# Plain fp32 products for two 128-position slices of the x tiles, residue rows in four loads, earlier gate logits, and a turned row ahead of two weight tiles

## The chip, the cores and the metric

The kernel runs on 8 cores of one Trainium2 chip. Each core has a matrix engine (TensorE, PE in the rows; its weight loads are PEld), a vector engine (VectorE, DVE), a scalar engine (ScalarE, ACT), GpSimd (POOL), and SyncE (SP), which here issues nearly all DMA transfers. The metric is the time of the slowest core in microseconds (us) for one execution. The kernel before takes 423.48 us, the median of 3 runs (423.42 to 424.12).

## The reference

One hybrid decoder block on x of 1024 positions by 1024 features, all in float32:

```python
h = rmsnorm(x, norm1_g)
aq, ak, av, gq, gk, gv, gr, glr, ga, gb = split(h @ w_in)      # 9744 columns
attn_out = dilated_attention_mixer(rope(aq), rope(ak), av)       # 3 window/dilation groups, 4 heads each
log_a = log_sigmoid(glr @ w_gate_lr + b_gate) / 16               # decay of each key channel
o_gla = rmsnorm(gla_chunked(gq, gk, gv, log_a)) * silu(gr)       # gated linear attention, 4 heads
x = x + (sigmoid(ga)*(attn_out @ w_branch_a) + sigmoid(gb)*(o_gla @ w_branch_b)) @ w_out
h2 = rmsnorm(x, norm2_g)
g, u = split(h2 @ w_ffn_in)                                      # 2 x 2816 columns
x = x + (silu(g) * u) @ w_ffn_down
return rmsnorm(x, norm_f_g)
```

## The kernel before, in words

**Tiling.** Each core computes 128 of the 1024 output positions. It forms the queries of those positions, the attention keys and values that they need (positions are called near, residue and tail by the window group that uses them), the linear-attention scores of its queries against all 1024 positions, and then the feed-forward part for its 128 rows. Values of the linear attention and of the first attention group are not formed for each position: scores are multiplied with the x tiles first, and the result, a row of features per query, with the value weights.

**Weights.** Weights and x come as units of 128 by 1024 numbers (512 KB), in the order of `unit_plan` (L79). SyncE loads unit n into a raw buffer (`load_unit`, L456, DMA at L474), as soon as TensorE has finished the unit that had the buffer before. ScalarE writes a rounded copy of the kind fp32r (L1226, `round_until`), VectorE subtracts it from the raw one and leaves the low part in the raw buffer (L1600, `split_until`). A product of two float32 matrices is then three products of such halves: high with low, high with high, low with high. ScalarE and VectorE work through the units in fixed order, some units ahead of TensorE, and their other work is written between the calls by hand. All engines run such lists written by hand and meet at semaphores. `multiplied` counts the units that TensorE has finished.

**Start.** The residue rows of x (x3t, 1 MB) come in two loads of 512 KB (L478), each followed by two units of k1. ScalarE scales and rounds eight feature slices into h3_hi (L1295), VectorE forms h3_lo (L1678), TensorE multiplies (`first_keys`, L723). Unit 0 is rounded half by ScalarE (L1232) and half by VectorE (L1683).

**Gate.** `near_keys` (L846) forms keys for near positions: for each feature slice k six products by four heads (`head_keys`, L850), then tail keys (`tail_keys`, L856). Between them stand other steps, by a table of feature slices. After slice 4 comes `fold_low_rank` (L822). ScalarE copies its result twice (L1369, L1371), VectorE subtracts (L1772, `split_low_rank`), and `gate_logits` (L906) multiplies it with the gate weights of a head. ScalarE's `soft_gate` (L1379) reads these logits, VectorE scans them (L1852 and following, `log_decays` and `differences`) and later reads the keys (L1777). `round_gate` (L1362) and `split_gate` (L1764) prepare the gate weights of a head, which GpSimd loads.

**x tiles.** For each of eight c a unit of x holds all 1024 positions by 128 features. `near_times_x(c)` (L1044) multiplies five slices of near positions with the banded attention probabilities, 64 or 32 query columns in each of 4 heads; `scores_times_x(c)` (L1079) multiplies eight slices with the linear-attention scores, 128 to 32 columns by 4 heads; `near_values` (L1056) is plain fp32 already; `times_values` (L1092) multiplies with the value weights. The probabilities and scores are rounded by ScalarE (L1458, L1411) and split by VectorE: `split_near` (L1807) and `split_own` (L1931).

**Middle.** After w_out, ScalarE and VectorE square, scale and turn the new rows in two halves (`square_half`, `round_half`; `gained_half`, `split_half`, L2020). The second half is released behind the weights of unit in1 up to MIDDLE_AHEAD = 4 further ones. The first feed-forward unit is closed by VectorE's L2083, and TensorE turns its result at L666.

Of the kernel before, what the change touches and what calls it, by code (L numbers as in the profile page):

```python
# [30 lines left out]
P = 128  # L31
# [166 lines left out]

def pieces(first, width):

    out = []
    while width:
        n = min(width, HALF - first % HALF)
        out.append((first, n))
        first, width = first + n, width - n
    return out


def block_program(nc):
# [26 lines left out]
    with ExitStack() as ctx:  # L236
# [22 lines left out]
        near_hi = sb("near_hi", 64, [P, HEADS, BAND], F32R)  # L259
        near_lo = sb("near_lo", 72, [P, HEADS, BAND], F32R)  # L260
        mask0 = sb("mask0", 153, [P, BAND])
        k_tail = sb("k_tail", 194, [P, HEADS * HD])
        at_hi = sb("at_hi", 128, [P, HEADS, KC, P], F32R)
        at_lo = sb("at_lo", 144, [P, HEADS, KC, P], F32R)
# [120 lines left out]
        x3_loaded = [sem(f"x3_loaded{j}") for j in range(2)]  # L385
        first_half_rounded = sem("first_half_rounded")
# [68 lines left out]
        def _(sp):  # L455
# [140 lines left out]
        def _(pe):  # L596
# [110 lines left out]
            def first_keys():  # L707

                flat = banks(2, HEADS * SUB // HALF)
                for j in range(4):  # L710
                    n = FIRST["k1"] + j
                    w_hi, w_lo = halves(n, 2)
                    for a, x, ready, count in ((w_hi, h3_hi, rounded, n + 1), (w_hi, h3_lo, h3_ready, 2 * j + 2),
# [3 lines left out]
                        for kk in range(2):  # L717
                            k = 2 * j + kk
                            if k == 1:
                                pe.wait_ge(first_half_rounded, 1)  # L720
# [125 lines left out]
            def near_keys(by_feature, by_head):  # L846
# [13 lines left out]
                for j in range(4):  # L860
# [49 lines left out]
            def outputs_and_low_rank():  # L910
# [5 lines left out]
                       5: lambda: gate_logits(0)}, {1: lambda: gate_logits(1)})  # L916
# [110 lines left out]

            def near_times_x(c):
# [37 lines left out]
            def scores_times_x(c):  # L1066
# [9 lines left out]
                for t in range(KC):  # L1076
                    q = max(0, 32 * (t - 4))
                    for a, s in ((x_hi, at_lo), (x_hi, at_hi), (x_lo, at_hi)):
                        mm = pe.matmul(dst[:, :, q:P], a[:, t, :], s[:, :, t, q:P],  # L1079
                                       start=(t == 0 and s is at_lo), stop=(t == KC - 1 and a is x_lo),  # L1080
                                       skip_group_check=True)
# [132 lines left out]
        def _(act):  # L1214
            sent = [0]

            def round_until(n):

                while sent[0] <= min(n, UNITS - 1):
# [9 lines left out]
            def round_first_half():  # L1229

                act.wait_ge(loaded[0], 16)
# [1007 lines left out]
```

## Time and profile before

| core 1, the slowest | |
|---|---|
| median of 3 runs | 423.48 us |
| profiled execution, its own time | 423.92 us |
| its span, first to last instruction | 422.28 us |
| TensorE busy | 410.5 us, 97% |
| weight loads of TensorE | 345.4 us, 82% |
| VectorE busy | 332.9 us, 79% |
| ScalarE busy | 284.8 us, 67% |
| DMA, mean over the span | 234 GB/s from HBM |
| spans of all cores | 419.6 to 422.3 us |

The span runs from the first to the last instruction of a core; 1.64 us of the execution lie outside. Busy shares say how much an engine worked, not what bounds the end. For that the rows further down show, for each place of the change, which engine waits for which. A timeline row stands for one or several equal instructions in a row; an "idle before" in brackets names the last thing waited for. "issue" is time in which the profile shows no release.

### The profile page before, as it was taken

What the parts mean: (1) busy time and instruction counts of PE and PEld (TensorE: products, weight loads), DVE (VectorE), ACT (ScalarE), POOL (GpSimd) and SP (SyncE); (2) the same over time, 40 slices, a digit from 0 to 9 for tenths busy, and PEclk for the clock granted to TensorE, in tenths of its full rate; (3) what the DMA queues carried; (4) which work ended last, traced back from release to release, by engine and by line L of the source; (5) the groups of instructions that cost most, each with busy time, mean ns of one, the idle gap of its engine ahead of it and who ended that gap; (6) DMA issues with size and microseconds to landing.
All of it is one profiled execution on the core that took longest, in us unless ns stands there. A gap on an engine that the chain in (4) does not pass through costs nothing.

```text
span 422.3 us, 5907 instructions; the slowest of 8 cores (419.6 to 422.3 us)
## 1 busy us (share of the span) xinstructions
PE 410.5 (97%) x2190; PEld 345.4 (82%) x2190; DVE 332.9 (79%) x466; ACT 284.8 (67%) x409; POOL 28.0 (7%) x40
## 2 busy tenths in 40 slices
PE   7999999999999999999999999999999999999994
PEld 5978998886777878888889889998887788888883
DVE  1769798899789889978845685626999998999875
ACT  2755768888649758468944565636677977886854
POOL 1340000000023022100000020000000000000001
PEclk9999999999999999999999999999999999999998
DMA  7999998883030013527999999644999999999951
GB/s 180 306 337 330 327 310 258 287 260 75 2 112 8 2 48 152 200 76 266 329 289 277 343 300 360 192 123 143 301 329 324 339 307 329 323 334 335 318 203 50
DMA packets 27739, 99.05 MB, mean 235 GB/s; under 512 B 3424, under 2 KB 3552, under 8 KB 27712
## 3 DMA queue, kind: packets, MB, share of 16 engines
q1 hardware_dynamic: 26928, 96.62, 71.3%
q0 software_dynamic: 784, 2.07, 1.9%
q8 instruction: 17, 0.28, 0.3%
q14 instruction: 10, 0.08, 0.1%
HBM read 98.15 MB, written 0.52 MB: 234 GB/s over the span
## 4 chain that ended last, share of the span: by engine, by line
PE 87%; DVE 6%; DMA 3%; ACT 2%; issue 1%; SPq 1%; ACTq 0%; DVEq 0%
PE ps L655 13%; PE ps L609 10%; PE ps L611 10%; PE ps L610 10%; PE ps L1079 9%; PE ps L850 5%; DVE wbuf L1600 3%; PE ps L1044 3%; DMA raw<-wstream 3%; PE ps L1092 2%; PE ps L666 2%; PE ps L1195 2%; PE ps L1197 2%; PE ps L1196 2%; PE ps L632 2%; PE ps L1056 2%
## 5 line engine op out<-in xcount | busy, mean ns | idle before, releaser
L1600 DVE TENSOR_TENSOR wbuf<-raw,wbuf 128x1024 fp32r<-128x1024 f32 x166 | 198.2, 1242 | 27.7 <-ACT wbuf L1226 26.8
L1226 ACT ACTIVATE wbuf<-raw 128x1024 fp32r<-128x1024 f32 x165 | 163.9, 1055 | 16.0 <-PE ps L1079 5.3
L609 PE MATMUL ps<-wbuf,h_hi 128*128 128x512 f32 x168 | 66.2, 394 | 0.5 <-DVE h_lo L2020 0.4
L611 PE MATMUL ps<-wbuf,h_lo 128*128 128x512 f32 x168 | 65.5, 390 | 0.0
L610 PE MATMUL ps<-wbuf,h_hi 128*128 128x512 f32 x168 | 65.4, 390 | 0.0
L609 PEld LDWEIGHTS ps<-wbuf,h_hi 128*128 128x128 f32 x168 | 31.6, 188 | 7.5 <-DVE h_lo L2020 1.3
L611 PEld LDWEIGHTS ps<-wbuf,h_lo 128*128 128x128 f32 x168 | 31.5, 188 | 6.7
L610 PEld LDWEIGHTS ps<-wbuf,h_hi 128*128 128x128 f32 x168 | 31.6, 188 | 6.1
L655 PE MATMUL ps<-ht_hi,wbuf 128*128 128x512 f32 x128 | 34.4, 391 | 0.0
L1079 PE MATMUL ps<-at_hi,wbuf 128*128 128x512 f32 (+3 forms) x128 | 34.1, 356 | 0.0
L655 PEld LDWEIGHTS ps<-ht_hi,wbuf 128*128 128x128 f32 x128 | 24.0, 188 | 5.3
L1996 DVE SCALAR_TENSOR_TENSOR ah_lo<-ps,vecs,ah_hi 128x512 fp32r<-128x512 f32 x8 | 6.0, 751 | 25.9 <-ACT ah_hi L1501 25.9
L1079 PEld LDWEIGHTS ps<-at_hi,wbuf 128*128 128x128 f32 x128 | 22.8, 188 | 3.3
L1079 PE MATMUL ps<-at_lo,wbuf 128*128 128x512 f32 (+1 forms) x64 | 22.4, 351 | 0.0
L1501 ACT ACTIVATE ah_hi<-ps,vecs 128x512 fp32r<-128x512 f32 x8 | 5.5, 687 | 24.4 <-PE ps L1079 24.4
L655 PE MATMUL ps<-ht_lo,wbuf 128*128 128x512 f32 x64 | 20.9, 408 | 0.9 <-issue 0.9
L850 PE MATMUL ps<-ht_hi,wbuf 128*128 128x512 f32 x64 | 19.8, 390 | 0.0
L1558 ACT ACTIVATE silu_g<-ps,stats 128x256 f32<-128x256 f32 x11 | 5.2, 475 | 17.7 <-PE ps L611 17.6
L1195 PE MATMUL ps<-wbuf,hid_hi 128*128 128x512 f32 x40 | 16.4, 411 | 0.0
L1197 PE MATMUL ps<-wbuf,hid_lo 128*128 128x512 f32 x40 | 15.7, 392 | 0.0
L1196 PE MATMUL ps<-wbuf,hid_hi 128*128 128x512 f32 x40 | 15.7, 391 | 0.0
L850 PEld LDWEIGHTS ps<-ht_hi,wbuf 128*128 128x128 f32 x64 | 12.0, 188 | 3.0 <-issue 0.5
(298 smaller groups left out, 770.9 us busy)
## 6 DMA issues: line engine op xcount, KB each, us to landing
raw<-wstream SPq DMA_DIRECT2D x158, 512.0 KB, 11.1
xt_raw<-xt SPq DMA_DIRECT2D x8, 512.0 KB, 12.6
raw<-xblk SPq DMA_DIRECT2D x8, 512.0 KB, 12.9
v_raw<-wv SPq DMA_DIRECT2D x4, 512.0 KB, 11.6
x_raw<-x3t SPq DMA_DIRECT2D x2, 512.0 KB, 8.9
rope<-c_rope POOLq DMA_DIRECT2D x1, 640.0 KB, 4.6
x<-xown SPq DMA_DIRECT2D x1, 512.0 KB, 12.9
gain_sb<-gain SPq DMA_DIRECT2D x1, 512.0 KB, 14.9
```

The costliest lines, as they stand in the source:

```text
L609: pe.matmul(dst, x_hi[:, k, :], w_lo[:, kk, :], start=first, stop=False)
L610: pe.matmul(dst, x_hi[:, k, :], w_hi[:, kk, :], start=False, stop=False)
L611: mm = pe.matmul(dst, x_lo[:, k, :], w_hi[:, kk, :], start=False, stop=last)
L655: mm = pe.matmul(flat[:, at:at + m], a[:, kk, cols], x(k, at - h * width, m), start=at // HALF not in opened, stop=(k == KC - 1 and a is w ...
L850: mm = pe.matmul(bank(3 + h), a[:, kk, h * HD:(h + 1) * HD], x[:, k, NEAR0:TAIL0], start=(k == 0 and x is ht_lo), stop=(k == KC - 1 and a ...
L1044: mm = pe.matmul(dst[:, :, q], a[:, NEAR0 // P + j, :], s[:, :, of], start=(j == order[0] and s is near_lo), stop=(j == order[-1] and a is ...
L1079: mm = pe.matmul(dst[:, :, q:P], a[:, t, :], s[:, :, t, q:P], start=(t == 0 and s is at_lo), stop=(t == KC - 1 and a is x_lo), skip_group_ ...
L1195: pe.matmul(bank(4 + half), x_hi, w_lo[:, kk, :], start=first, stop=False)
L1196: pe.matmul(bank(4 + half), x_hi, w_hi[:, kk, :], start=False, stop=False)
L1197: mm = pe.matmul(bank(4 + half), x_lo, w_hi[:, kk, :], start=False, stop=last)
L1226: act.activation(rounded_or_low[WHI[u]][:, :], raw[RAW[u]][:, :], ACT.Copy).then_inc(rounded, 1)
L1600: dve.tensor_tensor(rounded_or_low[RAW[u]][:, :], raw[RAW[u]][:, :], rounded_or_low[WHI[u]][:, :].bitcast(F32), ALU.subtract).then_inc(spl ...
```

## The change

Four edits.

1. In each x tile, slices 0 and 4 of `near_times_x` and slice 7 of `scores_times_x` (each with 128 moving columns) are multiplied once in plain fp32 instead of three times in halves. For that, ScalarE copies slice 3 of the tile, positions 384 to 511, to `x_copy` before it rounds, and from the fifth tile waits there for the product of the tile four before. The last slice, positions 896 to 1023, stays raw, since rounding and splitting take 896 of 1024 columns. ScalarE writes the matching probabilities and scores in plain form, and VectorE leaves them out of `split_near` (five operations to three) and `split_own` (four to three a head).
2. The residue rows come in four loads of 256 KB, each ahead of one unit. ScalarE rounds all of unit 0.
3. `gate_logits(0)` comes behind slice 5, head 2, six products earlier. ScalarE takes `soft_gate(0)` ahead of `round_gate(1)`, VectorE `log_decays(0)` ahead of `split_gate(1)`.
4. In the middle, the second half of the turned row comes ahead of one weight split on VectorE, and on ScalarE ahead of the rounding of two units, while one unit is rounded before its square.

TensorE's row at the gate, before (wbuf are weight buffers, ht the near rows, glr_t the low-rank gate input):

```order
L850 MATMUL ps<-ht_lo,wbuf_93 128x512
L850 MATMUL ps<-ht_hi,wbuf_93 128x512
L850 MATMUL ps<-ht_hi,wbuf_104 128x512
L850 MATMUL ps<-ht_lo,wbuf_93 128x512
L850 MATMUL ps<-ht_hi,wbuf_93 128x512
L850 MATMUL ps<-ht_hi,wbuf_104 128x512
L856 MATMUL ps<-wbuf_93,ht_lo 128x512
L856 MATMUL ps<-wbuf_93,ht_hi 128x512
L856 MATMUL ps<-wbuf_104,ht_hi 128x512
L906 MATMUL ps<-glr_t,gate_parts 128x512 x2
L856 MATMUL ps<-wbuf_94,ht_lo 128x512
L856 MATMUL ps<-wbuf_94,ht_hi 128x512
```

And after:

```order
L854 MATMUL ps<-ht_lo,wbuf_93 128x512
L854 MATMUL ps<-ht_hi,wbuf_93 128x512
L854 MATMUL ps<-ht_hi,wbuf_104 128x512
L912 MATMUL ps<-glr_t,gate_parts 128x512 x2
L854 MATMUL ps<-ht_lo,wbuf_93 128x512
L854 MATMUL ps<-ht_hi,wbuf_93 128x512
L854 MATMUL ps<-ht_hi,wbuf_104 128x512
L860 MATMUL ps<-wbuf_93,ht_lo 128x512
L860 MATMUL ps<-wbuf_93,ht_hi 128x512
L860 MATMUL ps<-wbuf_104,ht_hi 128x512
L860 MATMUL ps<-wbuf_94,ht_lo 128x512
L860 MATMUL ps<-wbuf_94,ht_hi 128x512
```

The two products that form the first gate logits (L906, now L912) stand six rows earlier, in front of the last head's products of slice 5 and its tail keys; the rest keeps its order.

TensorE's row at the start of the first x tile, before (near_hi, near_lo: probabilities; wbuf_129 and wbuf_104: the tile's halves; raw_64: the tile as loaded):

```order
L1044 MATMUL ps<-near_lo,wbuf_129 128x4x64
L1044 MATMUL ps<-near_hi,wbuf_129 128x4x64
L1044 MATMUL ps<-near_hi,wbuf_104 128x4x64
L1044 MATMUL ps<-near_lo,wbuf_129 128x4x32
L1044 MATMUL ps<-near_hi,wbuf_129 128x4x32
L1044 MATMUL ps<-near_hi,wbuf_104 128x4x32
L1044 MATMUL ps<-near_lo,wbuf_129 128x4x64
L1044 MATMUL ps<-near_hi,wbuf_129 128x4x64
L1044 MATMUL ps<-near_hi,wbuf_104 128x4x64
L1044 MATMUL ps<-near_lo,wbuf_129 128x4x32
L1044 MATMUL ps<-near_hi,wbuf_129 128x4x32
L1044 MATMUL ps<-near_hi,wbuf_104 128x4x32
```

And after:

```order
L1058 MATMUL ps<-near_lo,wbuf_129 128x4x64
L1058 MATMUL ps<-near_hi,wbuf_129 128x4x64
L1058 MATMUL ps<-near_hi,wbuf_104 128x4x64
L1054 MATMUL ps<-near_plain,x_copy 128x4x32
L1058 MATMUL ps<-near_lo,wbuf_129 128x4x64
L1058 MATMUL ps<-near_hi,wbuf_129 128x4x64
L1058 MATMUL ps<-near_hi,wbuf_104 128x4x64
L1054 MATMUL ps<-near_plain,raw_64 128x4x32
L1058 MATMUL ps<-near_lo,wbuf_129 128x4x64
L1058 MATMUL ps<-near_hi,wbuf_129 128x4x64
L1058 MATMUL ps<-near_hi,wbuf_104 128x4x64
L1093 MATMUL ps<-at_lo,wbuf_129 128x512
```

Three products of 128 columns (128x4x32) became one, twice in near_times_x; the scores' products (L1079, now L1093) follow four rows sooner.

VectorE's row in the middle, from the fourth unit before the second turned half to the first gated hidden, before:

```order
L1600 TENSOR_TENSOR wbuf_103<-raw_63,wbuf_93 128x1024
L1600 TENSOR_TENSOR wbuf_120<-raw_80,wbuf_131 128x1024
L1600 TENSOR_TENSOR wbuf_121<-raw_81,wbuf_132 128x1024
L1600 TENSOR_TENSOR wbuf_122<-raw_82,wbuf_94 128x1024
L2020 TENSOR_TENSOR h_lo<-ps,h_hi 128x512
L2070 TENSOR_TENSOR stats<-stats 128x1
L2075 RECIPROCAL stats<-stats 128x1
L1600 TENSOR_TENSOR wbuf_123<-raw_83,wbuf_95 128x1024
L1600 TENSOR_TENSOR wbuf_124<-raw_84,wbuf_96 128x1024
L1600 TENSOR_TENSOR wbuf_125<-raw_85,wbuf_128 128x1024
L1600 TENSOR_TENSOR wbuf_104<-raw_64,wbuf_130 128x1024
L2083 SCALAR_TENSOR_TENSOR hidden_229<-ps,stats,silu_g_227 128x256
```

And after:

```order
L1619 TENSOR_TENSOR wbuf_103<-raw_63,wbuf_93 128x1024
L1619 TENSOR_TENSOR wbuf_120<-raw_80,wbuf_131 128x1024
L1619 TENSOR_TENSOR wbuf_121<-raw_81,wbuf_132 128x1024
L2034 TENSOR_TENSOR h_lo<-ps,h_hi 128x512
L1619 TENSOR_TENSOR wbuf_122<-raw_82,wbuf_94 128x1024
L2085 TENSOR_TENSOR stats<-stats 128x1
L2090 RECIPROCAL stats<-stats 128x1
L1619 TENSOR_TENSOR wbuf_123<-raw_83,wbuf_95 128x1024
L1619 TENSOR_TENSOR wbuf_124<-raw_84,wbuf_96 128x1024
L1619 TENSOR_TENSOR wbuf_125<-raw_85,wbuf_128 128x1024
L1619 TENSOR_TENSOR wbuf_104<-raw_64,wbuf_130 128x1024
L2098 SCALAR_TENSOR_TENSOR hidden_232<-ps,stats,silu_g_230 128x256
```

The split of wbuf_122 moved from before to behind the second h_lo; the same operations stand ahead of the first gated hidden (L2083, now L2098).

The diff, cut to its core:

```diff
@@ sync
-            for j in range(2):
-                sp.dma_start(x3_raw[:, 4 * j:4 * j + 4, :], x3t[:, 4 * j:4 * j + 4, :]).then_inc(x3_loaded[j], 16)
-                load_unit(2 * j)
-                load_unit(2 * j + 1)
+            for j in range(4):
+                sp.dma_start(x3_raw[:, 2 * j:2 * j + 2, :], x3t[:, 2 * j:2 * j + 2, :]).then_inc(x3_loaded[j], 16)
+                load_unit(j)
@@ near_keys
+                                if (k, h) == (5, 2):
+                                    gate_logits(0)
...
-                       5: lambda: gate_logits(0)}, {1: lambda: gate_logits(1)})
+                       }, {1: lambda: gate_logits(1)})
@@ near_times_x
+                    if j in (0, NEAR_T - 1):
+                        pe.matmul(dst[:, :, q], x_copy[:, c % 4, :] if j == 0 else last_tokens(n), near_plain[:, :, of], start=False, stop=False,
+                                  skip_group_check=True)
+                        continue
@@ scores_times_x
-                for t in range(KC):
+                for t in range(KC - 1):
...
+                mm = pe.matmul(dst[:, :, P - 32:P], last_tokens(n), at_plain[:, :, KC - 1, P - 32:P], start=False,
+                               stop=True, skip_group_check=True)
@@ round_until (ScalarE)
-                    act.activation(rounded_or_low[WHI[u]][:, :], raw[RAW[u]][:, :], ACT.Copy).then_inc(rounded, 1)
+                    if PLAN[u][0] == "x":
+                        c = PLAN[u][1]
+                        if c >= 4:
+                            act.wait_ge(y_done, c - 3)
+                        act.activation(x_copy[:, c % 4, :], raw[RAW[u]][:, NEAR0:NEAR0 + P], ACT.Copy)
+                    act.activation(rounded_or_low[WHI[u]][:, 0:in_halves(u)], raw[RAW[u]][:, 0:in_halves(u)], ACT.Copy)\
+                        .then_inc(rounded, 1)
@@ ScalarE, start and gate
-                if k == 1:
-                    round_first_half()
-                elif k % 2:
+                if k % 2:
                     round_until(k // 2)
...
+            soft_gate(0)
             round_gate(1)
-            soft_gate(0)
@@ ScalarE, middle
             round_half(0, h2_hi, h2_turned, h2_rounded)
+            round_until(FIRST["in0"] + MIDDLE_AHEAD)
             square_half(1, x2_ready, ss2, row_squared)
+            round_until(FIRST["in0"] + 1 + MIDDLE_AHEAD)
+            round_half(1, h2_hi, h2_turned, h2_rounded)
             round_until(FIRST["in1"] + 1 + MIDDLE_AHEAD)
-            round_half(1, h2_hi, h2_turned, h2_rounded)
@@ VectorE
-                for j in range(NEAR_T):
+                for j in range(1, NEAR_T - 1):
...
-                for t in range(4):
+                for t in range(3):
...
+            log_decays(0)
             split_gate(1)
-            log_decays(0)
...
+            split_until(FIRST["in1"] + MIDDLE_AHEAD - 2)
+            split_half(1, h2_lo, h2_hi, h2_rounded, h2_ready)
             split_until(FIRST["in1"] + MIDDLE_AHEAD - 1)
-            split_half(1, h2_lo, h2_hi, h2_rounded, h2_ready)
```

## Rows read from the trace of the kernel before

**Rows 1.** The spans of two cores; columns: us, mean granted TensorE clock.

```profile
core 1: 422.3 us, clock 0.996
core 2: 421.4 us, clock 0.996
```

**Rows 2.** TensorE's waits, core 1; columns: releaser, us in total, times, longest.

```profile
PE ps L723 <- ACT wbuf L1232: 1.6, 1, 1.6
PE ps L723 <- ACT wbuf L1226: 0.6, 1, 0.6
PE ps L609 <- DVE h_lo L2020: 0.4, 1, 0.4
```

**Rows 3.** The chain in order of time, core 1, x tiles; start us, us.

```profile
218.17 4.57 PE ps L1079 x24
222.74 0.94 PE ps L1056 x8
223.68 1.43 PE ps L1092 x12
225.12 1.75 PE ps L1044 x15
```

**Rows 4.** The chain in order of time, core 1, near keys.

```profile
110.02 1.82 PE ps L675 x4
...
120.86 0.45 PE ps L906 x2
```

**Rows 5.** Timeline of core 1, the start; start us, us, idle before.

```profile
16.09 1.06 ACT L1226 ACTIVATE wbuf<-raw 128x1024 fp32r<-128x1024 f32 x1 [1.45 <-DMA raw<-wstream]
...
18.80 1.04 ACT L1226 ACTIVATE wbuf<-raw 128x1024 fp32r<-128x1024 f32 x1
...
23.67 0.50 PE L632 MATMUL ps<-wbuf,h_hi 128*128 128x512 f32 x1 [0.45 <-DVE wbuf L1600]
```

**Rows 6.** Busy time by engine and, last, DMA share and GB/s, core 1.

```profile
13.00:14.00 1.00, 1.00 (x11) 1.00 (x10) 0.74 (x1) 0.28 (x1) 0.00 (x0) 1.00 1.06 324
```

**Rows 7.** Timeline of TensorE on core 2, two places.

```profile
66.45 0.50 PE L632 MATMUL ps<-wbuf,h_hi 128*128 128x512 f32 x1 [0.58 <-DVE wbuf L1600]
...
128.47 0.70 PE L655 MATMUL ps<-ht_lo,wbuf 128*128 128x512 f32 x2
```

**Rows 8.** Timeline of ScalarE on core 2.

```profile
59.73 1.06 ACT L1226 ACTIVATE wbuf<-raw 128x1024 fp32r<-128x1024 f32 x1 [2.03 <-DMA raw<-wstream]
```

**Rows 9.** Timeline of TensorE on core 1, the gate.

```profile
119.33 0.39 PE L850 MATMUL ps<-ht_lo,wbuf 128*128 128x512 f32 x1
...
129.47 0.70 PE L655 MATMUL ps<-ht_lo,wbuf 128*128 128x512 f32 x2 [0.90 <-issue]
```

**Rows 10.** Timeline of VectorE on core 1, the gate.

```profile
119.19 1.23 DVE L1772 TENSOR_TENSOR glr_t<-ps,glr_t 64x1024 fp32r<-64x1024 f32 x1
...
128.68 2.48 DVE L1777 TENSOR_TENSOR k<-ps,rstd_b 128x512 f32<-128x512 f32 x4
```

**Rows 11.** Timeline of ScalarE on core 1, the gate.

```profile
122.62 0.31 ACT L1362 ACTIVATE gate_parts<-gate_raw 128x128 fp32r<-128x128 f32 x1 [3.45 <-DMA gate_raw<-wgate]
122.83 1.10 ACT L1379 ACTIVATE soft<-ps,vecs 128x1024 f32<-128x1024 f32 x1
```

**Rows 12.** Timeline of VectorE on core 1, the last decays.

```profile
163.82 1.79 DVE L1807 SCALAR_TENSOR_TENSOR near_lo<-ps,stats,near_hi 128x128 fp32r<-128x128 f32 x5 [0.84 <-ACT near_hi L1458]
...
175.36 0.67 DVE L1892 TENSOR_TENSOR k_mid<-ps,k_mid 128x512 f32<-128x512 f32 x1
```

**Rows 13.** Timeline of TensorE on core 1, the last decays.

```profile
176.13 1.13 PE L961 MATMUL ps<-q_far,k_end 128*128 128x128 f32 x8 [0.25 <-issue]
```

**Rows 14.** Timeline of VectorE on core 1, the middle.

```profile
333.65 0.47 DVE L2083 SCALAR_TENSOR_TENSOR hidden<-ps,stats,silu_g 128x256 f32<-128x256 f32 x1
```

**Rows 15.** Timeline of TensorE on core 1, the middle.

```profile
334.18 0.44 PE L666 MATMUL ps<-ident,hidden 128*128 128x128 f32 x2
```

**Rows 16.** Timeline of ScalarE on core 1, late feed-forward.

```profile
403.50 1.06 ACT L1226 ACTIVATE wbuf<-raw 128x1024 fp32r<-128x1024 f32 x1 [0.88 <-DMA raw<-wstream]
```

More of the change, by code:

```diff
@@ L196, with in_halves @@
 W_INDEX = {n: i for i, n in enumerate(WSTREAM)}
+def in_halves(n):
+    return UNIT - P if PLAN[n][0] == "x" else UNIT
 def pieces(first, width):
@@ L263, in block_program @@
         at_hi = sb("at_hi", 128, [P, HEADS, KC, P], F32R)
+        at_plain = sb("at_plain", 128, [P, HEADS, KC, P])
         at_lo = sb("at_lo", 144, [P, HEADS, KC, P], F32R)
@@ L384, in block_program @@
         rounded, split, multiplied = (sem(n) for n in ("rounded", "split", "multiplied"))
-        x3_loaded = [sem(f"x3_loaded{j}") for j in range(2)]
-        first_half_rounded = sem("first_half_rounded")
+        x3_loaded = [sem(f"x3_loaded{j}") for j in range(4)]
         gain1_loaded = sem("gain1_loaded")
@@ L1025, in _, with last_tokens @@
             own("ga1", 3)
+            def last_tokens(n):
+                return raw[RAW[n]][:, UNIT - P:UNIT]
             def near_times_x(c):
@@ L1075, in scores_times_x @@
                 dst = bank(2 + c % 2).rearrange("p (h q) -> p h q", h=HEADS)
-                for t in range(KC):
+                for t in range(KC - 1):
                     q = max(0, 32 * (t - 4))
                     for a, s in ((x_hi, at_lo), (x_hi, at_hi), (x_lo, at_hi)):
-                        mm = pe.matmul(dst[:, :, q:P], a[:, t, :], s[:, :, t, q:P],
-                                       start=(t == 0 and s is at_lo), stop=(t == KC - 1 and a is x_lo),
-                                       skip_group_check=True)
+                        pe.matmul(dst[:, :, q:P], a[:, t, :], s[:, :, t, q:P], start=(t == 0 and s is at_lo), stop=False,
+                                  skip_group_check=True)
+                mm = pe.matmul(dst[:, :, P - 32:P], last_tokens(n), at_plain[:, :, KC - 1, P - 32:P], start=False,
+                               stop=True, skip_group_check=True)
                 mm.then_inc(multiplied, 1)
@@ L1225, in round_until @@
                     act.wait_ge(loaded[u % LANDINGS], 16 * (u // LANDINGS + 1))
-                    act.activation(rounded_or_low[WHI[u]][:, :], raw[RAW[u]][:, :], ACT.Copy).then_inc(rounded, 1)
+                    if PLAN[u][0] == "x":
[5 more added lines that the diff above has]
+                        .then_inc(rounded, 1)
                     sent[0] += 1
-            def round_first_half():
-                act.wait_ge(loaded[0], 16)
-                act.activation(rounded_or_low[WHI[0]][:, 0:HALF], raw[RAW[0]][:, 0:HALF], ACT.Copy).then_inc(rounded, 1)
-                sent[0] = 1
             def ahead(name, lead=AHEAD):
@@ L1599, in split_until @@
                     dve.wait_ge(rounded, u + 1)
-                    dve.tensor_tensor(rounded_or_low[RAW[u]][:, :], raw[RAW[u]][:, :],
-                                      rounded_or_low[WHI[u]][:, :].bitcast(F32), ALU.subtract).then_inc(split, 1)
+                    cols = slice(0, in_halves(u))
+                    dve.tensor_tensor(rounded_or_low[RAW[u]][:, cols], raw[RAW[u]][:, cols],
+                                      rounded_or_low[WHI[u]][:, cols].bitcast(F32), ALU.subtract).then_inc(split, 1)
                     sent[0] += 1
@@ L1680, in _ @@
                                          ALU.mult, ALU.subtract).then_inc(h3_ready, 1)
-                if k == 1:
-                    dve.wait_ge(loaded[0], 16)
-                    dve.tensor_copy(rounded_or_low[WHI[0]][:, HALF:UNIT], raw[RAW[0]][:, HALF:UNIT])\
-                        .then_inc(first_half_rounded, 1)
-                    dve.wait_ge(first_half_rounded, 1)
                 if k % 2:
```

13 lines of the change are left out of this document (8 added, 5 removed).

## The prediction

> **What bounds the kernel now.** I read the cores first, then TensorE's waits, then the chain of waits in two stretches, then the timelines around each place that the change touches. The spans differ by under 3 us, and core 1 is the longest, core 2 0.9 shorter [rows 1]. The reader is to see in the waits how little TensorE stands idle on core 1: 1.6 us before its first product, 0.6 for a weight unit at the start, 0.4 at the middle [rows 2], and a few pieces named below. Beyond those the core computes without a break, so only three things can shorten it: fewer or shorter matmuls, an earlier start, or one of these small waits. The chain through a period of the x tiles shows TensorE alone: the loop over the eight c has no wait of another engine in it [rows 3].
>
> **Plain products.** What goes: in each of eight x tiles three sites of three rounded products with 128 moving columns become one plain product each, 24 sites. A rounded one: L1044's fifteen take 1.75 us [rows 3]. Nine of them have 256 columns, and the twelve of L1092, all of 256 columns, take 1.43, 0.119 each [rows 3]; (1.75 − 9 × 0.119) / 6 = 0.113 for one with 128. Three are 0.34. A plain one: the four of L1056 have 128 columns, stand in the trace as eight instructions and take 0.94, so 0.235 each [rows 3]. A site saves 0.34 − 0.235 = 0.105, and 24 save **2.5 us**. Its bounds: at best the plain product takes two of the smallest slots seen (0.223, saving 2.7 in all). At worst it behaves like the wide plain product: L675's two, with 512 columns, take 1.82, 0.91 each, against 0.45 for L906's two rounded ones, 0.225 each [rows 4], four to one. A quarter of 0.91 would again be 0.23 for 128 columns; but if the ratio of four held at 128 columns too, one would take 0.45 and the 24 would cost 2.7 us more. I take the value of L1056, since its operands have just this size and kind.
> The Trainium skill, page "FP8 and Floating Point Precision", section "TensorE Precision Notes", has true FP32 as four passes through the array. By that rule, with each pass as long as a rounded product of 128 columns, the change would lose there; it is the slower rival below. The row of the 512-column product agrees with four passes, and the row of L1056 does not charge a whole slot for each at 128 columns.
> What lies beside it: ScalarE copies one slice more for each x tile and rounds 896 columns instead of 1024; VectorE subtracts 896. Neither stands on the chain there [rows 3], so that is nothing. ScalarE's new wait, for the product with the tile four before, asks for something some 26 us (three periods of 8.7) older than the tile's own use. A copy that came late would hold ScalarE's roundings queued behind it and then TensorE; nothing in the chain is near that.
>
> **Residue rows in four loads.** On core 1 unit 2 lands just before ScalarE takes it up at 16.09, and TensorE starts on v1 at 23.67 after a wait for VectorE [rows 5]; between stand ScalarE's roundings and squares in one row. Ahead of unit 2 stood two residue loads (1 MB) and two units; now three quarters of the rows (768 KB). At 324 GB/s [rows 6] 256 KB are **0.8 us**. Unit 3 has as many bytes ahead of it as before, but ScalarE takes it up at 18.80 without a wait [rows 5]; I take it to have landed 0.8 earlier than that, so that the 0.8 goes through. The first product comes earlier too (unit 0 has 256 KB less ahead of it), less 0.4 for rounding the unit in one piece of about 1.05 us instead of half a unit in 0.63; that only fills TensorE's wait. Bounds: nothing (smaller loads move fewer bytes a microsecond, or issuing two more eats it) to 0.8; I take 0.8 on core 1. On core 2 it is otherwise: ScalarE waited 2.03 for a weight unit until 59.73, and TensorE then 0.58 at 66.45 [rows 7, 8]. These transfers come no sooner for a faster start, so the gain is swallowed there: 0 on core 2, if that late transfer comes again.
> The Trainium skill, page "DMA: Bandwidth & Descriptors", section "Bandwidth", has as its rule to batch transfers to at least 1 MiB for three quarters of the peak, which speaks against halving 512 KB loads. The trace here moves over 300 GB/s with 512 KB loads; by the rule the start would gain less than the sum says, which the first rival prices.
>
> **First gate logits two heads up.** The two products of L906 move ahead of six of 0.227 us. Their new slot on core 1 is 119.33 [rows 9]. They need VectorE's L1772, which runs from 119.19 to 120.42 [rows 10] and itself follows ScalarE's copy, so it isn't earlier. TensorE would stand from 119.33 to about 120.52 (0.1 for the handover): **1.19 us** lost on every core, as the same two steps stand in the same distance on all of them. Queued behind it is all of TensorE's row. What it gives back: ScalarE takes the first soft gate after about 121.1 instead of 122.83, where it had waited 3.45 for a gate load [rows 11], and VectorE's scans and L1777 follow some 1.1 earlier than 128.68 [rows 10], even with the gate split now behind the first decays. TensorE's idle 0.90 at 129.47 [rows 9] goes, since TensorE itself arrives later. Net +0.3 us on core 1. Core 2 has no idle there: its L655 starts at 128.47 right behind the one before [rows 7]. It pays the whole 1.19. Bounds: 0 (if L1772 came before the slot) to 1.3.
>
> **Smaller splits.** split_near (five operations in 1.79 us [rows 12]) loses two, and split_own one in four. At 176.13 TensorE waits 0.25 for VectorE's L1892, which ends at 176.03 [rows 12, 13], in a row of VectorE's without a gap from the split on. Two fewer, 0.7 at 0.36 each, are more than the wait: it goes, with its refill **0.3 to 0.4 us**; next is TensorE itself. I take 0.35.
>
> **Turned row ahead of the tiles.** One weight split of 1.2 us moves from before to behind the second half of the turned row (L2020), which removes TensorE's 0.42 [rows 2]. But the first gated hidden (L2083) stands behind the same operations in another order: VectorE ends it at 334.12, and TensorE's L666 starts on it at 334.18 [rows 14, 15]. TensorE gets there 0.5 sooner and waits there instead. Gain **0.1**, bounds 0 and 0.5.
>
> **To the end.** In the feed-forward part the weights arrive little ahead of their use: ScalarE waits 0.88 for a unit at 403.50 [rows 16]. Transfers are issued when TensorE frees a buffer, so they move with it; if they did not, at most that 0.9 would be lost.
>
> **The sum.** Core 1: 422.3 − 2.5 − 0.8 + 0.3 − 0.35 − 0.1 = 418.9. Core 2: 421.4 − 2.5 + 1.2 − 0.35 − 0.1 = 419.7 with its late transfer, 418.9 without. The slowest core is thus core 2 or level with core 1; I take 419.3. The profiled run's own time was 423.92 with a span of 422.28, 1.64 outside, and 0.44 above the median of the runs shown. 419.3 + 1.64 − 0.44 = **420.5 us**, own range 420.0 to 421.3.
>
> **Rivals.**
> The start gives nothing anywhere: smaller loads, or later transfers as on core 2, swallow it. For it: ScalarE's 2.03 us wait on core 2 [rows 8]; against: on core 1 no such wait shows in TensorE's list [rows 2]. Core 1 419.7, core 2 419.7: 420.9.
> The gate's stall is not there, because L1772 comes in time or TensorE's queue hides it. For it: only that the products moved by a mere 1.36 us; against: both rows [rows 9, 10]. The idle of 0.90 on core 1 would then be given back for its own sake. Core 1 417.8, core 2 418.5: 419.7.
> The plain product costs what three rounded ones cost. For it: nothing but that raw operands may load more slowly into the array; against: L1056 [rows 3]. Core 2 then 422.2: 423.4, no change to be told.
> Slower: a plain product takes a rounded slot for each of four passes, 0.45 instead of 0.34, at all 24 sites. From three slots on the term stops being a gain, and with core 2's stall of 1.19 the whole kernel is slower by more than can be told from no change from about 3.4. For it: the ratio in [rows 4]; against: L1056. 422.2 + 2.7 = 424.9, so 426.1.
>
> **How the numbers follow.** Forecast 0.56, no start gain 0.20, no stall 0.10, three slots 0.07, four slots 0.04, the rest 0.03, spread. The time is the likeliest's, 420.5. The range from 419.3 to 422.2 takes in the first three cases, a tile term down to half of its size, and the unknown of which core ends last. A measurement of this kernel can tell 0.2%, 0.85 us, from no change. Faster than 422.6: 0.90; within: 0.06; slower: 0.04.
>
> **What would show it.** Plain products with 128 columns: two instructions each, 0.235 per product, L1044's nine rounded and two plain ones 1.54 per tile instead of 1.75. TensorE on v1 at about 22.9 on core 1. An idle of 1.2 us before the first gate logits near 119, none before L655 at 129, none at 176, and one at L666 by 333 in place of the one at L2020. The forecast is wrong if the plain products take over 0.3 each, if the logits start without a wait, or if the slowest core is one whose transfers came late by more than 1 us.

## The result, and the profile after

The changed kernel takes 422.43 us, the median of 22 runs (420.86 to 425.57); the kernel before, timed beside it, 423.77. The ratio is 0.9969, with a 95% interval of 0.9956 to 0.9982: some 1.3 us faster. In some executions the cores of one die run at a lower clock and end some per cent later; the ratios leave these executions out, and "the mean core" below is the mean span of all cores that ran at their normal clock. The forecast was 420.5 us, with a range up to 422.2. It had the sign right and more than doubled the gain.

The spans of the profiled execution of the changed kernel (us and mean granted clock):

```profile
core 0: 418.9 us, clock 0.996
core 1: 418.8 us, clock 0.996
core 2: 417.9 us, clock 0.999
...
core 5: 419.4 us, clock 0.997
```

The slowest core ends at 419.4, which is the 419.3 of the forecast. But this execution took 421.16 us, 1.27 below the median of its kernel. That is the first lesson of this result: one profiled execution stood 0.44 above its median before and 1.27 below it after, and what lies between them is not the gain.

TensorE's waits on core 5 of the changed kernel (releaser, us in total, times, longest), which answer to [rows 2]:

```profile
PE ps L727 <- ACT wbuf L1246: 1.5, 2, 0.8
...
PE ps L912 <- DVE glr_t L1786: 1.1, 1, 1.1
PE ps L672 <- DVE hidden L2098: 0.6, 1, 0.6
PE ps L638 <- DVE wbuf L1619: 0.5, 1, 0.5
```

The wait for the second turned half (L2020 before) is gone, and one of 0.6 stands at the turn of the first gated hidden. The first gate logits (L912) wait 1.1 us, as they do on all eight cores, where the forecast had 1.19. No wait stands at the last decays.

The chain of one x-tile period on the same core (start us, us, what), beside [rows 3]:

```profile
217.29 4.30 PE ps L1093 x21
221.59 0.22 PE ps L1095 x2
221.82 0.89 PE ps L1070 x8
222.71 1.44 PE ps L1107 x12
224.15 0.36 PE ps L1058 x3
224.51 0.22 PE ps L1054 x2
224.73 0.35 PE ps L1058 x3
225.08 0.22 PE ps L1054 x2
225.30 0.35 PE ps L1058 x3
225.65 4.30 PE ps L1093 x21
```

A period is 225.65 − 217.29 = 8.36 us. Before, its four rows add up to 4.57 + 0.94 + 1.43 + 1.75 = 8.69 [rows 3]. A plain product takes 0.22 (two instructions), not the 0.235 of the forecast. near_times_x takes 1.50 instead of 1.75, the scores 4.52 instead of 4.57, and the plain near_values 0.89 instead of 0.94, now that they follow a plain product. From the first product of near_times_x to the end of the tile loop each of the eight cores is 2.9 us shorter, where the forecast had 2.5. Up to the turn of the last hidden rows in the feed-forward part each core keeps that gain to within 0.2 us.

The gate, the last decays and the middle in the changed kernel, core 5, TensorE's timeline (start us, us; in brackets the idle before):

```profile
120.59 0.70 PE L912 MATMUL ps<-glr_t,gate_parts 128*128 128x512 f32 x2 [1.07 <-DVE glr_t L1786]
...
129.77 0.61 PE L661 MATMUL ps<-ht_lo,wbuf 128*128 128x512 f32 x2
...
175.95 1.05 PE L967 MATMUL ps<-q_far,k_end 128*128 128x128 f32 x8
...
331.00 0.44 PE L672 MATMUL ps<-ident,hidden 128*128 128x128 f32 x2 [0.60 <-DVE hidden L2098]
```

VectorE's timeline for the gate on the same core:

```profile
119.21 1.23 DVE L1786 TENSOR_TENSOR glr_t<-ps,glr_t 64x1024 fp32r<-64x1024 f32 x1
...
122.53 2.34 DVE L1866 TENSOR_TENSOR_SCAN b_cum<-restart,soft 128x512 f32<-128x512 f32 x2 [0.83 <-ACT soft L1392]
```

and ScalarE's:

```profile
121.38 1.12 ACT L1392 ACTIVATE soft<-ps,vecs 128x1024 f32<-128x1024 f32 x1 [2.20 <-PE ps L912]
```

TensorE stands for 1.07 us at the logits, since VectorE ends the low half at 120.44. ScalarE then takes the soft gate at 121.38, and TensorE arrives at L661 (L655 before) without a wait. Compare [rows 9 to 11].

At 175.95, the last decays, no wait is left [rows 13]. In the middle TensorE now waits 0.60 for the gated hidden [rows 15].

At the start, core 1 does what the forecast said of it: TensorE reaches v1 (the weight units behind k1) at 22.56 instead of 23.67, where 22.9 was forecast. But ScalarE takes up unit 3 behind a wait for its load, where it had none before at 18.80 [rows 5]:

```profile
17.95 1.06 ACT L1246 ACTIVATE wbuf<-raw 128x1024 fp32r<-128x1024 f32 x1 [1.11 <-DMA raw<-wstream]
```

And core 1 is not the typical core. In the profile before, its unit 2 landed at 16.06, the latest of the eight cores; the mean of 56 cores with two loads of residue rows is 14.56. Over all profiled cores with 12 warm-ups, v1 is reached at 22.63 with four loads (24 cores) and at 22.56 with two (56 cores), so the start gained nothing.

### The profile page after: what moved, and what is told of

Read it like the earlier page. It is cut to its first block, busy times and chain, and to the rows that moved or that the text cites. A ratio compares the mean times of both kernels' runs of the same rounds, so it can differ in the third digit from the quotient of the medians.

```text
span 419.4 us, 5862 instructions; the slowest of 8 cores (417.8 to 419.4 us)
## 1 busy us (share of the span) xinstructions
PE 408.0 (97%) x2166; PEld 343.3 (82%) x2166; DVE 330.2 (79%) x459; ACT 286.5 (68%) x417; POOL 27.7 (7%) x40
## 4 chain that ended last, share of the span: by engine, by line
PE 84%; DVE 7%; ACT 3%; DMA 3%; SPq 1%; issue 1%; ACTq 0%; DVEq 0%
PE ps L661 13%; PE ps L615 10%; PE ps L617 9%; PE ps L616 9%; PE ps L1093 8%; DVE wbuf L1619 5%; PE ps L854 4%; DMA raw<-wstream 3%; PE ps L1107 2%; PE ps L672 2%; PE ps L1210 2%; PE ps L1212 2%; PE ps L1211 2%; PE ps L1058 2%; PE ps L638 2%; PE ps L640 2%
## 5 line engine op out<-in xcount | busy, mean ns | idle before, releaser
L1619 DVE TENSOR_TENSOR wbuf<-raw,wbuf 128x1024 fp32r<-128x1024 f32 (+1 forms) x166 | 197.4, 1236 | 30.7 <-ACT wbuf L1246 30.0
L1246 ACT ACTIVATE wbuf<-raw 128x1024 fp32r<-128x1024 f32 (+1 forms) x166 | 164.8, 1049 | 17.8 <-DMA raw<-wstream 8.6
L661 PE MATMUL ps<-ht_hi,wbuf 128*128 128x512 f32 x128 | 34.4, 391 | 0.0
L1093 PE MATMUL ps<-at_hi,wbuf 128*128 128x512 f32 (+2 forms) x112 | 31.7, 367 | 0.0
L661 PEld LDWEIGHTS ps<-ht_hi,wbuf 128*128 128x128 f32 x128 | 24.0, 188 | 5.3
L1093 PEld LDWEIGHTS ps<-at_hi,wbuf 128*128 128x128 f32 x112 | 20.4, 188 | 3.2
L1517 ACT ACTIVATE ah_hi<-ps,vecs 128x512 fp32r<-128x512 f32 x8 | 5.5, 687 | 22.8 <-PE ps L1095 22.8
L661 PE MATMUL ps<-ht_lo,wbuf 128*128 128x512 f32 x64 | 20.9, 407 | 0.0
L1093 PE MATMUL ps<-at_lo,wbuf 128*128 128x512 f32 (+2 forms) x56 | 20.6, 367 | 0.0
```

What stands on the lines that cost most here:

```text
L661: mm = pe.matmul(flat[:, at:at + m], a[:, kk, cols], x(k, at - h * width, m), start=at // HALF not in opened, stop=(k == KC - 1 and a is w ...
L1093: pe.matmul(dst[:, :, q:P], a[:, t, :], s[:, :, t, q:P], start=(t == 0 and s is at_lo), stop=False, skip_group_check=True)
L1246: act.activation(rounded_or_low[WHI[u]][:, 0:in_halves(u)], raw[RAW[u]][:, 0:in_halves(u)], ACT.Copy)\
L1619: dve.tensor_tensor(rounded_or_low[RAW[u]][:, cols], raw[RAW[u]][:, cols], rounded_or_low[WHI[u]][:, cols].bitcast(F32), ALU.subtract).the ...
```

## The experiments

Each ratio is one of times against the kernel before, timed on the same chip, with its 95% interval. Where few executions enter a ratio, the mean core is the sharper number. For the kernel before it is 420.3 us (212 core spans; 420.3 and 420.2 in two more timings), with a standard deviation of 0.9.

**One edit at a time.** The edits are those of the diff above, each put alone into the kernel before.

Edit 1, the plain products and the shorter splits:

```diff
+                    if j in (0, NEAR_T - 1):
+                        pe.matmul(dst[:, :, q], x_copy[:, c % 4, :] if j == 0 else last_tokens(n), near_plain[:, :, of], start=False, stop=False,
```

> The kernel before with edit 1 alone (plain products, the shorter splits). Theory A, each edit keeps its own price and the rest of the forecast was missed at the start and the gate: the tile stretch 2.9 us shorter, the wait at the last decays gone (0.45), so every core 3.3 us shorter and the time at 0.992 of before, some 420.3 us. Rival B, the gain of the tiles is partly lost to the slowest core (disturbances at the start that differ from run to run): every core 3.3 shorter, but the time only 1.5 to 2.5 us shorter. Rival C, the gain needs the other edits: under 1.5 us.

Measured: 0.9925 (0.9909 to 0.9942), 419.98 us, mean core 416.95 against 420.3. So this edit alone is 3.3 us faster, more than twice what the whole change brings. The mean core and the time move alike, which is theory A and not B or C. Its TensorE waits on core 1:

```profile
PE ps L617 <- DVE h_lo L2047: 0.4, 1, 0.4
PE ps L674 <- DVE x2g L2086: 0.2, 1, 0.2
PE ps L731 <- ACT wbuf L1255: 0.2, 1, 0.2
```

There is no wait at a gate, and the one at the second turned half is still there.

Edit 2, the residue rows in four loads, unit 0 rounded whole:

```diff
-            for j in range(2):
+            for j in range(4):
+                sp.dma_start(x3_raw[:, 2 * j:2 * j + 2, :], x3t[:, 2 * j:2 * j + 2, :]).then_inc(x3_loaded[j], 16)
+                load_unit(j)
```

> The kernel before with edit 2 alone (four loads of the residue rows, unit 0 rounded whole). Theory A: the loads land no sooner in the end (unit 3 later by 0.5 to 1.5 us), TensorE reaches v1 at the same time within 0.5 us, time within 0.5 us of before. Forecast on record: 0.8 us faster. Rival D: it adds cores that start late, slower by 0.5 to 1.5 us through the slowest of eight.

Measured: 1.0023 (1.0006 to 1.0041), 1.0 us slower; mean core 420.8, 0.5 slower. The forecast of 0.8 faster is refuted. In its profile v1 is reached at 22.8 on the mean of the eight cores, level with the 22.6 of the cores with two loads, as theory A has it; the loss that the timing shows is not seen there.

Edit 3, the first gate logits six products earlier, with the two swaps:

```diff
+                                if (k, h) == (5, 2):
+                                    gate_logits(0)
```

> The kernel before with edit 3 alone (first gate logits six products earlier). Theory A: TensorE idles 1.1 us (1.4 with the refill) at the logits on every core, and what it had idled before L655 (0 to 1.0, by core) is given back: the slowest core 0.3 to 1.4 slower, time 0.5 to 1.3 us longer. Forecast on record: 0.3 on core 1, 1.2 on cores without that idle. Rival: no change (within 0.3), if the cores that end last are those with the idle.

Measured: 1.0026 (1.0012 to 1.0039), 1.1 us slower; mean core 421.3, 1.0 slower. It has the wait of the changed kernel, here on its core 2, and the others of before:

```profile
PE ps L908 <- DVE glr_t L1774: 1.1, 1, 1.1
...
PE ps L609 <- DVE h_lo L2022: 0.4, 1, 0.4
PE ps L963 <- issue: 0.2, 1, 0.2
```

Edit 4, the turned row ahead of one split:

```diff
+            split_until(FIRST["in1"] + MIDDLE_AHEAD - 2)
+            split_half(1, h2_lo, h2_hi, h2_rounded, h2_ready)
```

> The kernel before with edit 4 alone (second half of the turned row ahead of one weight split). Theory A: the wait at the second half of the turned row goes, one of the same size comes at the turn of the first gated hidden, time within 0.3 us of before. Rival: up to 0.5 us faster, if VectorE's row shortens.

Measured: 0.9998 (0.9987 to 1.0010). On all eight cores the wait of 0.4 at the second turned half is gone, and one of 0.6 stands at the gated hidden, as TensorE's list on core 3 says (L2086 here is L2083 of before):

```profile
PE ps L723 <- ACT wbuf L1232: 3.0, 1, 3.0
...
PE ps L666 <- DVE hidden L2086: 0.6, 1, 0.6
```

On the mean core the four edits give −3.35, +0.5, +1.0 and −0.1, in sum −2.0. The changed kernel gives −1.4 (418.9), and in a second timing −1.7 (418.5). They add up to within 0.3 to 0.6.

**The changed kernel without edit 2:**

> The changed kernel without edit 2 (two loads, halved rounding, as before), edits 1, 3 and 4 in it. If the edits add up (edit 1 0.9925, edit 3 1.0026, edit 4 0.9998): 0.995 of before, 421.3 us, about 1.0 us faster than the changed kernel. Rival: edit 2 costs nothing beside the others, 422.4 as the changed kernel.

Measured: 0.9961 (0.9927 to 0.9995), mean core 417.9, which is 1.0 below the changed kernel's 418.9 (0.5 below its second timing). So edit 2 is a loss in the company of the others too. Only the mean core shows it: the interval of this ratio, from three executions, holds that of the changed kernel too.

**Which piece of edit 2.** First the rounding alone, with two loads:

```diff
-                if k == 1:
-                    round_first_half()
-                elif k % 2:
+                if k % 2:
```

> The kernel before with one piece of edit 2 alone: ScalarE rounds all of unit 0, the residue rows still come in two loads. Theory E, the loss of edit 2 (0.0023 of the time, 1.0 us) comes from the loads: this one is within 0.4 us of before. Rival F, it comes from the rounding, which puts 0.4 us more on ScalarE's row at the start: 0.4 to 1.0 us slower.

Measured: 1.0001 (0.9977 to 1.0025), mean core 420.4, level with before. It is not the rounding (rival F). Then four loads in the old order of bytes:

```diff
+                for i in (2 * j, 2 * j + 1):
+                    sp.dma_start(x3_raw[:, 2 * i:2 * i + 2, :], x3t[:, 2 * i:2 * i + 2, :]).then_inc(x3_loaded[i], 16)
                 load_unit(2 * j)
                 load_unit(2 * j + 1)
```

> The kernel before with unit 0 rounded whole and the residue rows in four loads, but in the old order of bytes (two loads, units 0 and 1, two loads, units 2 and 3). Theory E1, smaller and more loads are what costs (they issue later and move fewer bytes a microsecond): as slow as edit 2 alone, 0.7 to 1.3 us over before. Theory E2, the interleaved order costs: level with the kernel that only rounds unit 0 whole.

Measured: it has no ratio; its 60 core spans at the normal clock have a mean of 421.6, 1.2 above the kernel that only rounds whole, timed on the same chip. So E1: more and smaller loads cost, and the interleaved order of edit 2 (420.8, in another timing) seems to win part of it back. In the profiles its six cores at the normal clock reach v1 at 24.2, those of the kernel that only rounds whole at 23.1.

Theory E1 named two reasons, later issues and fewer bytes a microsecond. The traces can tell them apart. First the bytes, on core 0 of both kernels from 3 to 8 us (busy time and count of each engine, then PEclk, DMA share, GB/s). The kernel that only rounds whole:

```profile
3.00:8.00 5.00, 5.00 (x21) 4.06 (x20) 0.11 (x1) 0.73 (x2) 0.00 (x0) 1.00 0.92 214
```

and the one with four loads in the old order:

```profile
3.00:8.00 5.00, 5.00 (x21) 4.07 (x20) 0.88 (x2) 0.91 (x2) 0.00 (x0) 1.00 0.78 187
```

The mean of the eight cores is 237 GB/s (192 to 274) against 174 (156 to 198). Late issues are not the reason there: the first four loads, 1.5 MB, are issued by 3.0 us, in 0.4 us each, and only 0.9 MB moves from 3 to 8 us. In the trace a residue load of 256 KB moves in packets of 2 KB, a weight unit in packets of 4 KB. From 3 to 17 us those of 2 KB took 165 ns each on the mean and those of 4 KB 191, so the small ones move fewer bytes for their time. With edit 2 the stretch from 3 to 8 us has 204 GB/s (24 cores) against 236 with two loads (56 cores). Packet size was not varied by itself, so it is the likely reason and not a shown one.

The issues of SyncE are later too. The kernel with edit 2 alone, core 3, SyncE's row at the start:

```profile
2.56 2.73 SPq L473 DMA_DIRECT2D raw<-wstream  x1
5.34 1.25 SPq L477 DMA_DIRECT2D x_raw<-x3t  x1
6.62 0.78 SPq L473 DMA_DIRECT2D raw<-wstream  x1
7.45 0.65 SPq L477 DMA_DIRECT2D x_raw<-x3t  x1
8.14 1.51 SPq L473 DMA_DIRECT2D raw<-wstream  x2
```

and the kernel before on core 3:

```profile
2.56 0.79 SPq L478 DMA_DIRECT2D x_raw<-x3t  x1
3.39 5.83 SPq L474 DMA_DIRECT2D raw<-wstream  x7
```

The first three loads take SyncE 0.4 us each to issue, those behind them 0.4 to 2.7. Two more loads ahead delay every issue behind them. Taken over the profiles (48 cores with two loads, 24 with edit 2, all with 12 warm-ups), unit 3 is issued at 6.35 instead of 4.44. It lands at 17.07 instead of 16.18, and the first unit of v1 at 18.73 instead of 17.69. Unit 2 does land 0.8 earlier (13.77 instead of 14.58), just as the forecast worked out; what follows it is later by 0.9 to 1.0. TensorE waits for unit 3 (0.2 to 0.7 us) in 6 of the 24 cores with four loads and in none of the 56 with two. The later issue need not be the cause: unit 3 lands 10.7 us behind it. With edit 2 the share of busy DMA engines is 0.85 from 3 to 8 us (0.93 with two loads) and 0.99 from 8 to 17, so they seldom stand idle for want of a load.

**The swaps without the move,** beside edit 1:

```diff
+            soft_gate(0)
             round_gate(1)
-            soft_gate(0)
...
+            log_decays(0)
             split_gate(1)
-            log_decays(0)
```

> Edit 1 and, of edit 3, only ScalarE's and VectorE's swaps (soft gate 0 and decays 0 ahead of the next head's gate weights); TensorE's row keeps its place. Theory A: the stall at the logits is gone, the idle before L655 too on the cores that had it, so 0.2 to 0.5 us faster than edit 1 alone (419.98 in its undisturbed runs). Rival: the same as edit 1 alone, since the cores that end last are late at the start and have no idle there.

Measured: 0.9903, but with an interval of 0.9848 to 0.9958 that holds edit 1 alone. The mean core is 417.8, 0.8 above edit 1 alone, so the expected gain isn't there. TensorE's row tells why, core 1:

```profile
125.71 0.73 PE L914 MATMUL ps<-glr_t,gate_parts 128*128 128x512 f32 x2 [0.83 <-DVE gate_parts L1791]
```

The second head's logits now wait for their gate weights, which VectorE splits only behind the first scans; this on all eight cores. So the swaps alone do not pay, and both halves of edit 3 together do not either, since the early logits cost 1.1. The early logits without the swaps were not run.

**The clock at the start.** In the profile of edit 2 alone, core 0 shows what makes one core end 3 us behind another (busy time, count, and then PEclk, DMA share, GB/s at the end of each row):

```profile
9.00:11.00 2.00, 0.00 (x0) 0.00 (x0) 0.23 (x1) 0.98 (x2) 0.00 (x0) 1.00 1.03 363
11.00:12.00 1.00, 0.87 (x4) 0.87 (x5) 0.89 (x1) 0.98 (x4) 0.00 (x0) 0.61 1.03 401
12.00:13.00 1.00, 1.00 (x7) 1.00 (x6) 1.00 (x3) 0.95 (x1) 0.00 (x0) 0.50 1.03 397
13.00:14.00 1.00, 1.00 (x6) 1.00 (x6) 1.00 (x2) 0.83 (x2) 0.00 (x0) 0.50 1.04 422
14.00:15.00 1.00, 1.00 (x7) 1.00 (x7) 1.00 (x3) 0.66 (x2) 0.61 (x2) 0.68 1.05 369
15.00:16.00 1.00, 1.00 (x11) 1.00 (x10) 0.54 (x2) 1.00 (x2) 1.00 (x2) 1.00 0.97 356
```

TensorE had ended its warm-up products at 8.23 and stood idle until 11.13. From then to 14.5 it was granted half of its clock (1.2 of 2.4 GHz) and made 6 or 7 products a microsecond instead of 10 or 11. Its first unit had come late (174 GB/s from 3 to 8 us), the later ones early (363 to 422 GB/s, unit 3 at 16.3); now TensorE itself was the bound, and reached v1 at 24.3. Of the 88 cores profiled with 12 warm-ups at the normal clock of the first 20 us, 24 have this dip. All 24 had stood idle for 1.78 us or more ahead of the first product; of the 64 without it only three had (2.0, 2.0 and 2.3). With two loads the 13 cores with the dip take 13.0 to 13.1 us from the first product to v1. The others take 11.6 at the least and 12.3 on the mean, as many of them wait for a unit on the way. So the dip costs up to 1.5 us, and 0.8 on the mean. The cores with it reach v1 at 23.8 and those without at 22.2; the other half of that difference is their first product, 0.8 later. Ten of these eleven profiled executions have the dip on at least one core. It is on the slowest of the cores at the normal clock in six, and within 0.1 us of the slowest in two more.

The Trainium skill, page "TensorE: Matmul & The Clock Gate", section "What's actually happening", says that the throttled clock is the default and activity releases it. The rows agree: 0.50 after the idle, 1.00 again behind some microseconds of products.

So 15 instead of 12 warm-ups (WARM_UPS, L70), whose result nobody reads, were put into three kernels:

```diff
-WARM_UPS = 12
+WARM_UPS = 15
```

> Edit 1 alone, and 15 instead of 12 warm-up products of TensorE ahead of its first real one (their result is never read). Theory K, a core whose TensorE stands idle for 1.8 us or more ahead of its first product falls to the lower clock for some 3 us and reaches v1 1.4 us late (23 of the 80 cores profiled so far did, all with 1.78 us of idle or more): three more warm-ups (about 1.3 us) take the idle away, so hardly a core dips, the mean core is 0.2 to 0.4 us and the slowest 0.3 to 0.9 us faster than edit 1 alone. Rival L, the dip has another cause: the same number of dips. Rival M, the warm-ups hold up the first product on early cores: up to 0.5 us slower.

> Edit 2 alone, with 15 warm-ups. Theory K: what edit 2 lost (0.5 us on the mean core, 1.0 in the time) was the dips, more of them through a first product that comes later or an idle that lasts longer; with the idle filled it is level with before or 0.3 faster. Rival N, smaller loads deliver late: still 0.5 us slower on the mean core.

> The changed kernel with 15 warm-ups. Theory K: 0.3 to 0.9 us faster than the changed kernel (0.9969), so about 0.995 of before. Rivals L and M as for edit 1: level or slower.

> Edit 1 alone once more, beside the one with 15 warm-ups on the same chip: 0.9925 of before as in its first run, 0.990 to 0.994.

In this timing all eight cores had a mean granted clock of about 0.93, with the kernel before too (443.15 us). The ratios are 0.9944 (0.9932 to 0.9957), 1.0010 (0.9997 to 1.0024), 1.0009 (0.9991 to 1.0027) and, for edit 1 again, 0.9935 (0.9919 to 0.9951). They don't compare with the others, and the added warm-ups brought edit 1 nothing there (0.9944 against 0.9935). The same kernels once more, and the changed kernel beside them:

> The changed kernel with 15 warm-ups, once more. Theory K (dips of the clock at the start): no dips, 0.3 to 0.9 us faster than the changed kernel beside it. Rival N (loads late): level with it. Rival M (warm-ups hold up early cores): up to 0.5 us slower.

> The changed kernel once more, as the neighbour of the one with 15 warm-ups: 0.9969 of before as on record, within 0.9956 to 0.9982.

> Edit 2 alone with 15 warm-ups, once more. Theory K: level with before or 0.3 us faster, against 1.0023 without the added warm-ups. Rival N: 1.0015 to 1.0030.

> Edit 1 alone with 15 warm-ups, once more. Theory K: 0.9910 to 0.9920 of before. Rival M: 0.993 to 0.994.

Measured: the changed kernel 0.9966 (0.9946 to 0.9986) and with 15 warm-ups 0.9949 (0.9931 to 0.9968); edit 2 alone with 15 warm-ups 0.9999 (0.9986 to 1.0011), against 1.0023 with 12; edit 1 alone with 15 warm-ups 0.9917 (0.9904 to 0.9930), against 0.9925. In the three profiles no core of 24 has the dip. The standard deviation of the core spans falls from 1.0 to 0.6 (changed kernel) and from 1.1 to 0.6 (edit 2). Core 6 of edit 2 with 15 warm-ups, in the same view as above:

```profile
11.00:12.00 1.00, 0.27 (x2) 0.27 (x3) 0.29 (x1) 1.00 (x3) 0.00 (x0) 1.00 1.11 408
12.00:13.00 1.00, 1.00 (x10) 1.00 (x10) 1.00 (x2) 0.97 (x3) 0.00 (x0) 1.00 0.99 397
13.00:14.00 1.00, 1.00 (x11) 1.00 (x10) 1.00 (x3) 1.00 (x3) 0.00 (x0) 1.00 1.05 397
```

Its first product came at 11.73, later than that of the core above, after 1.29 us of idle instead of 2.90, and the clock stayed. So the dips go when the idle is filled, in 24 of 24 cores. Nothing shows that the dips are what edit 2 costs. They are about as frequent with four loads (5 of 24 cores) as with two (13 of 56), and with them gone its mean core is at 420.5, still 0.4 above before (420.2 in that timing, with 12 warm-ups). The kernel before was not run with 15 warm-ups. What is left of the loss fits the later loads, but the traces do not show where it arises: v1 comes only 0.07 later on the mean core, within a spread (standard deviation) of 0.9 over cores. On the mean core the added warm-ups themselves gained little: 0.3 on the changed kernel (418.5 to 418.2), 0.1 on edit 1 against a kernel before that was 0.2 lower too. The intervals of each pair with 12 and 15 warm-ups overlap, so the gain in time from the warm-ups alone (0.0008 to 0.0024) is likely but not settled.

The best version that stands beyond the noise is edit 1 alone: 0.9925 of before with 12 warm-ups and 0.9917 (419.8 us) with 15, beside 0.9966 (421.4 us) of the changed kernel in that same timing.

## Why the prediction was wrong

The forecast stood 1.9 us under the measured time, outside its range. By its own steps:

- **Plain products:** the mechanism was right, the term mis-sized to the safe side. 2.5 us forecast, 2.9 measured: a plain product took 0.22, not 0.235, and the plain products that follow it got cheaper too. The slower rival (a full slot for each of four passes) did not come, and neither did the one of equal cost.
- **Smaller splits:** 0.35 forecast. The wait at the last decays is gone on all cores, worth 0.4 to 0.5.
- **Gate:** 1.19 forecast at the logits, 1.07 to 1.1 of idle measured on every core. The wait before L655 went where there had been one. Edit 3 alone costs 1.0 on the mean core. The mechanism was right. Only the price of 0.3 on core 1 let it look cheaper than it is, as five of the eight cores had 0.2 or nothing to give back before L655.
- **Turned row:** right, 0.1 forecast, nothing measured, with the wait at the gated hidden as named.
- **Residue rows, the step that failed.** "Unit 3 has as many bytes ahead of it as before" was taken to mean that it lands when it did before, ahead of its use, so that the 0.8 us of unit 2 goes through. Unit 2 came 0.8 earlier, but unit 3 landed 0.9 later for the same bytes, as the stream of smaller loads is slower at first and their issues are later. TensorE then waits for unit 3 on a quarter of the cores. The term is +0.5 on the mean core and +1.0 in the time, instead of −0.8. It was also read off core 1, whose unit 2 was the latest of all; there v1 did come 1.1 earlier, while over all cores it came at 22.63 against 22.56. The bounds of the step were 0 to 0.8, although the same sentence named both smaller loads and two more issues; a loss belonged in them, and rival 1 should have been worked out below nothing. "That only fills TensorE's wait" holds only for the mean: the first product came 0.3 earlier with four loads, and later on cores like core 0 of edit 2 alone. The Trainium skill's rule of loads of 1 MiB or more (page "DMA: Bandwidth & Descriptors", section "Bandwidth"), cited against this step, pointed the right way: the kernel with four loads in the old order moved 174 GB/s from 3 to 8 us, where the one with two moved 237.
- **From one execution to the median, the second step that failed.** The sum took off from 422.28 and 421.37, cores of one execution in which the mean core was 421.1; over many executions it is 420.3 and the slowest 421.6. Then "0.44 above the median" was taken off as if the changed kernel would keep it. Which core is the slowest is drawn anew in each execution, at the start above all, by late loads and by the dips. The changed kernel's slowest core has a mean of 420.7 over its 22 executions, 1.8 above its mean core. That the profiled execution of the changed kernel ended at 419.4, beside the forecast of 419.3, was luck.

Set against the mean core (forecast −2.6: 2.5, 0.35, 0.8 and 0.1 less 1.2; measured −1.4 and −1.7), the start alone accounts for 1.3 of the miss. The tiles and splits give 0.5 back and the gate 0.2. That leaves 0.3 to 0.6 by which the changed kernel is slower than its edits one by one; the two timings of it differ by 0.3, and the rest stays open. In the rival without the gate's stall, core 1 comes to 417.7 by the forecast's own terms, not 417.8; core 2 sets that rival, so nothing changes.

## What to carry to other kernels

Splitting a load so that the first piece comes earlier can move the bound to a later piece, and smaller pieces need not flow as fast: work out when the last one is issued and lands, not only the first. Where eight cores must all end, take the base of a sum from the spread over cores, look whether the core that a term is read from is typical, and ask what draws the slowest. And a change of several edits is worth timing edit by edit: here one alone gains 3.3 us, and two others give back 2 of them.

## What the runs showed of the hardware

- TensorE's granted clock fell to half for about 3 us behind the idle at the start in 24 of 88 cores, all with 1.78 us of idle or more (three more cores had as much and kept the clock). It cost up to 1.5 us. With three more warm-up products it stayed up in 24 of 24 cores.
- SyncE needed 0.4 us for each of its first three issues of 256 or 512 KB, and 0.4 to 2.7 us for those behind them. Why was not tested.
- With the 1 MB of residue rows in four loads (packets of 2 KB) in place of two (4 KB), and the same order of bytes, the core received 174 instead of 237 GB/s from 3 to 8 us.
- A plain fp32 product of 128 columns takes 0.22 us, and a rounded one some 0.11 (an estimate from [rows 3]), two to one; with 512 columns the rows of before had four to one [rows 4]. So one plain product is cheaper than three rounded ones at 128 columns and dearer at 512.
